# Expanding a bias table in HBM by two broadcast stores from SBUF in place of one store and 32 copies

**Profile.** The page is one execution under the profiler, slowest core; times in us unless marked ns, Lnnn a source line. Parts: engine busy times, 40 slices in busy tenths (PEclk is TensorE's granted clock), DMA queues, the critical chain, the costliest instruction groups (busy, mean ns, idle before and its releaser), DMA issues. The chain is left out here.

```text
span 2226.5 us, 41252 instructions
## 1 busy us (share of the span) xinstructions
PE 2139.3 (96%) x15404; PEld 2070.9 (93%) x15404; DVE 1164.5 (52%) x1376; ACT 740.3 (33%) x893; POOL 385.9 (17%) x505
## 2 busy tenths in 40 slices
PE   7999999999999999999999999799999799999995
PEld 5999999989999999999999999698998799999995
DVE  3444444445555445565786666464656644444433
ACT  4433333322323233333322323233333333333332
POOL 0000000021111000044661110322224400000000
PEclk9999999999999999999999999899999999999997
DMA  6566676654545566666656655777777854555543
GB/s 184 160 201 200 196 207 202 199 164 144 155 142 147 165 178 174 174 180 183 198 179 199 203 175 163 223 233 231 227 244 249 267 166 147 152 150 149 153 147 112
DMA packets 339284, 407.49 MB, mean 183 GB/s; under 512 B 17084, under 2 KB 317436, under 8 KB 338264
## 3 DMA queue, kind: packets, MB, share of 16 engines
q1 hardware_dynamic: 297336, 297.15, 45.7%
q0 software_dynamic: 25696, 87.29, 12.7%
q10 hardware_dynamic: 16192, 22.29, 2.9%
HBM read 376.66 MB, written 34.13 MB: 184 GB/s over the span
## 5 line engine op out<-in xcount | busy, mean ns | idle before, releaser
L242 PE MATMUL bank<-XH,hi 128*128 128x320 f32 (+1 forms) x4416 | 1366.2, 309 | 36.8 <-DVE lo L230 8.5
L243 PE MATMUL bank<-XL,hi 128*128 128x320 f32 (+1 forms) x4416 | 1343.5, 304 | 0.0
L244 PE MATMUL bank<-XH,lo 128*128 128x320 f32 (+1 forms) x4416 | 1343.2, 304 | 0.0
L230 DVE TENSOR_TENSOR lo<-raw,hi 128x1024 fp32r<-128x1024 f32 (+1 forms) x552 | 705.8, 1282 | 718.0 <-ACT hi L226 717.3
L226 ACT ACTIVATE hi<-raw 128x1024 fp32r<-128x1024 f32 (+1 forms) x552 | 577.7, 1052 | 936.6 <-PE bank L244 740.5
L242 PEld LDWEIGHTS bank<-XH,hi 128*128 128x128 f32 x4416 | 839.1, 190 | 47.8 <-issue 32.4
L243 PEld LDWEIGHTS bank<-XL,hi 128*128 128x128 f32 x4416 | 839.2, 190 | 2.0
L244 PEld LDWEIGHTS bank<-XH,lo 128*128 128x128 f32 x4416 | 838.4, 190 | 0.0
L1508 POOL TENSOR_TENSOR deck<-deck 128x512 f32 (+2 forms) x22 | 34.8, 1602 | 405.9 <-ACT deck L1355 405.9
L407 POOL DMA_DIRECT2D biasP<-biasD x16 | 8.6, 535 | 327.8 <-PE bank L244 327.8
L676 DVE SCALAR_TENSOR_TENSOR keep<-relu,wN,keep 128x128 f32<-128x128 f32 x64 | 23.9, 416 | 63.0 <-ACT relu L657 63.0
(11 more groups left out here) (230 smaller groups left out, 1185.4 us busy)
## 6 DMA issues: line engine op xcount, KB each, us to landing
raw<-w_in SPq DMA_DIRECT2D x416, 512.0 KB, 3.8
raw<-w_out SPq DMA_DIRECT2D x128, 512.0 KB, 3.7
deck<-cache_k POOLq DMA_DIRECT2D x64, 256.0 KB, 4.1
projT<-stg ACTq DMA_DIRECT2D x36, 320.0 KB, 2.7
keep<-cache_v POOLq DMA_DIRECT2D x40, 256.0 KB, 3.6
deck<-cache_v POOLq DMA_DIRECT2D x24, 256.0 KB, 3.3
xN<-x_prompt ACTq DMA_DIRECT2D x8, 512.0 KB, 10.4
ipg<-cache_idx_k POOLq DMA_DIRECT2D x64, 64.0 KB, 2.5
```

The costliest lines, as they stand in the source:

```text
L230: nc.vector.tensor_tensor(lo[:, slot, :, 0:width], raw[:, slot, :, 0:width], hi[:, slot, :, 0:width].bitcast(F32), ALU.subtract).then_inc( ...
L242: nc.tensor.matmul(sums, wh, XH[:, k, t0:N], start=first, stop=False)
L243: nc.tensor.matmul(sums, wh, XL[:, k, t0:N], start=False, stop=False)
L244: mm = nc.tensor.matmul(sums, wl, XH[:, k, t0:N], start=False, stop=last)
```

**Starting point.**

- median of three executions: 2228.29 us (2227.7 to 2232.92)
- the profiled execution: 2228.29 us, span 2226.5 us, mean granted clock 0.986
- TensorE matmul busy: 2139.3 us (96%)
- VectorE busy: 1164.5 us (52%)
- ScalarE busy: 740.3 us (33%)
- GpSimd busy: 385.9 us (17%)
- HBM: 376.66 MB read, 34.13 MB written

**Computes.**

```python
def t5_bucket(dist):
    max_exact = N_BUCKETS // 2
    d = jnp.maximum(dist, 0)
    df = jnp.maximum(d.astype(F32), 1.0)
    large = max_exact + (jnp.log(df / max_exact) / math.log(MAX_DISTANCE / max_exact)
                         * (N_BUCKETS - max_exact)).astype(jnp.int32)
    large = jnp.minimum(large, N_BUCKETS - 1)
    return jnp.where(d < max_exact, d, large)

def sparse_attend(q, k_sel, v_sel, sel_pos, q_pos, valid, rel_bias):
    ...
    bucket = t5_bucket(q_pos[None, :, None] - sel_pos)
    bias = rel_bias[bucket].astype(F32).reshape(B, T, K, N_KV_HEADS, R)
    logits = logits + jnp.transpose(bias, (0, 1, 3, 4, 2))
```

**Modification.** The table `biasD` in HBM goes. Two transfers read `bvec` in SBUF with a broadcast dimension and write all heads of `biasP` and of `biasS`; they are issued together as soon as `bvec` is there, and no longer wait for the matmuls of the segment "qi". The bytes written to `biasP` and `biasS` are the same.

```diff
--- before.py
+++ after.py
@@ -108,7 +108,6 @@
     wsc = dram("wsc", (1, N_S * IH))
     scores = dram("scores", (N_S, LS))
     BIAS_W = T_P + P
-    biasD = dram("biasD", (H, VEC))
     biasP = dram("biasP", (H, P * BIAS_W))
     biasS = dram("biasS", (H, T_S * (LS + T_S)))
 
@@ -400,15 +399,11 @@
                 pool.dma_start(wsc.rearrange("o (p h) -> (o p) h", h=IH), wN[0:N_S, 2, :]).then_inc(s_outA, 16)
 
                 pool.wait_ge(s_bvecc, 1)
-                pool.dma_start(biasD, bvec[:]).then_inc(s_bias, 16)
-                pool.wait_ge(s_bias, 16)
-                for h in range(H):
-                    pool.wait_ge(chunk_used, CH * (h // 2 * 2 + 2))
-                    pool.dma_start(biasP[h].rearrange("(c n) -> c n", n=BIAS_W),
-                                   biasD[h:h + 1, VEC - BIAS_W:VEC].to_broadcast([P, BIAS_W])).then_inc(s_bias, 16)
-                    pool.dma_start(biasS[h].rearrange("(c n) -> c n", n=LS + T_S),
-                                   biasD[h:h + 1, 0:LS + T_S].to_broadcast([T_S, LS + T_S])).then_inc(s_bias, 16)
-                pool.wait_ge(s_bias, 16 + 32 * H)
+                pool.dma_start(biasP.rearrange("h (c n) -> h c n", n=BIAS_W),
+                               bvec[:, VEC - BIAS_W:VEC].unsqueeze(1).to_broadcast([H, P, BIAS_W])).then_inc(s_bias, 16)
+                pool.dma_start(biasS.rearrange("h (c n) -> h c n", n=LS + T_S),
+                               bvec[:, 0:LS + T_S].unsqueeze(1).to_broadcast([H, T_S, LS + T_S])).then_inc(s_bias, 16)
+                pool.wait_ge(s_bias, 32)
                 pool.wait_ge(s_outA, 64)
 
             @block.scalar
```

**Effect.** New time over old: 1.0121, so slower.

The changed kernel takes 2255.78 us (2254.22 to 2256.75) against 2227.99 us for the kernel before: the medians lie 27.8 us apart, and the means have a ratio of 1.0121 (95% interval 1.0109 to 1.0134). The granted clock over the whole span is 0.978. The chip reads 372.99 MB of HBM instead of 376.66 MB, and that saving shows nowhere in the time.

The account below looks back on a forecast made before the run. TensorE was taken to bound the stage: 0 us gained from removing the stores, 0 from GpSimd's idle time, 1 us added by the burst (0 - 0 + 1), giving 2229 us, range 2226 to 2240.

Parts of the forecast that it names:

- TensorE bounds the stage, and taking out the 32 paced stores gains nothing: From 73 to 96 and 280 to 420 us TensorE is always busy; nothing waits for the bias stores, gain 0.
- The added cost is a burst beside the weight loads: Near 75 us, 3.6 MB asked for at once from 16 SBUF partitions beside weight chunks; expected cost 1 us.
- How long the burst lasts: Burst near 75 us: 3.6 MB lasts 12.5 us at the 295 GB/s of the x-row burst at 1754 us.
- The time that a load may take before TensorE runs dry: Weight loads are issued 20.1 us before their matmuls; the split needs 2.3 us, leaving about 17.8 us.
- a load of 16.3 us: Weight load held up for the whole burst: 12.5 + 3.8 = 16.3 us, inside 17.8, so little or no stall.
- The rival that was named, slow reads from 16 partitions: Burst at half rate: load takes 29 us, TensorE starves some 11 us, about 2239 us; chance 0.30 for any slowdown.

Follow-up runs that it names:

- four test kernels: Edits of the changed kernel: burst read from HBM, 2231.96 us; SBUF source in eight paced pieces, 2228.29; burst from 128 partitions, 2229.1; from 16 partitions lying apart, 2235.47.

**Why the prediction was wrong.**

The changed kernel is slower because its burst of 3.7 MB is read from 16 neighbouring partitions of SBUF at about 96 GB/s. For some 36 us it holds the 16 DMA engines that also bring the weights. The weight load that suffered most landed after 37.9 us, TensorE stood 22.9 us, and its clock then restarted at the lower level. With the bias vector laid out otherwise in SBUF, storing the same bytes at the same moment cost far less: read from 16 partitions eight apart the kernel took 2235.47 us, and read from 128 partitions 2229.1 us, against 2229.38 us for the kernel before.

- **TensorE bounds the stage, and taking out the 32 paced stores gains nothing: right.** From 280 to 420 us both kernels make 1169 matmuls in 140 us, and the 3.7 MB less that were read from HBM bought no time.
- **The added cost is a burst beside the weight loads: right.** The prediction saw the only price in a burst that delays weight loads. TensorE's one large new wait, 22.9 us, leads over VectorE and ScalarE to a late weight load.
- **How long the burst lasts: wrong, and this is the step that failed.** The prediction took 12.5 us for the 3.6 MB, from the 295 GB/s that all DMA moved during another burst of the kernel, which loads x rows from HBM into 128 or 64 partitions of SBUF; that rate counts the weights as well. The store of `biasP` took 36.1 us. Between 80 and 112 us the burst moved 3.08 MB, 96 GB/s, and each packet of 4.4 KB held its engine for 704 ns; these packets took 95% of the engines' time, and 421 weight packets got through instead of 5864. Read from 16 partitions eight apart a packet took 318 ns, from 128 partitions 186 ns, and from HBM 215 ns.
- **The time that a load may take before TensorE runs dry: too long by 2.8 us.** The prediction had 17.8 us: seven chunks, 20.1 us, less 2.3 us for the split of a chunk on ScalarE and VectorE. The longest load less TensorE's loss was 37.9 - 22.9 = 15.0 us in the changed kernel, 19.6 - 4.6 = 15.0 us with the partitions apart, and 15.5 - 0.6 = 14.9 us with the burst read from HBM. So the pipeline hides 15 us. The split comes off twice: SyncE loads into a slot only when the chunk four before it has been split, and the new chunk must be split as well. The late load was issued at 78.6 us, 17.5 us and not 20.1 us before TensorE ran dry at 96.1 us, and from the start of its split to its first matmul it took another 118.98 - 116.61 = 2.4 us, which leaves 15.1 us. So a load of 16.3 us, which the prediction called just inside, would have been 1.3 us outside. With the burst read from 128 partitions the longest load took 12.2 us, under 15, and TensorE lost nothing.
- **The rival that was named, slow reads from 16 partitions for about 2239 us: right in kind, too small.** It assumed half the rate, a load of 29 us and 11 us lost by TensorE, where 37.9 and 22.9 us were measured. The burst lasted about three times as long as the 12.5 us that the prediction had worked out.
- **The clock.** The prediction did not count it. The granted clock was 1.00 from 84 to 96 us, while TensorE was busy, and 0.50, the lower of the two levels, from 100 to 116 us, while it had no matmul. At the restart it was still 0.50, and matmuls began 0.21 us apart; from 122.28 us on they began 0.12 us apart:

```profile
118.98 0.58 PE L241 MATMUL bank<-XH,hi 128*128 128x256 f32 x1 [22.86 <-DVE lo L229]
...
121.71 0.41 PE L241 MATMUL bank<-XH,hi 128*128 128x256 f32 x1
121.92 0.40 PE L242 MATMUL bank<-XL,hi 128*128 128x256 f32 x1
122.14 0.30 PE L243 MATMUL bank<-XH,lo 128*128 128x256 f32 x1
122.28 0.28 PE L241 MATMUL bank<-XH,hi 128*128 128x256 f32 x1
122.39 0.28 PE L242 MATMUL bank<-XL,hi 128*128 128x256 f32 x1
```

The first line shows the wait of 22.86 us that ends, the last the full pace. Fourteen spacings from 118.98 to 122.14 us took 3.16 us instead of 14 x 0.12 = 1.68, a further 1.5 us.

The sum: 22.9 + 1.5 = 24.4 us. The trace bears it out at the next block, whose first GpSimd instruction starts at 468.2 us instead of 443.0, 25.2 us later, of which 0.7 us already stood at 74 us. That accounts for 24.5 of the 27.8 us between the medians, or of 26.4 us against 29 later executions of the kernel before (median 2229.38 us). The other 2 to 3 us appear in the later blocks, about 2 us of them between the first and the last load of bias rows, which lie 461.9 us apart in the changed kernel and 459.9 us in the kernel before. In the four test kernels they lie 460.0 to 464.2 us apart, and two of them, 463.6 us with the burst read from 128 partitions and 464.2 us with it cut into eight paced pieces, were no slower than the kernel before in their timed runs. So nothing ties this remainder to the change, and it stays open.

Which partitions the burst reads decides its rate, as the 704 and 318 ns with 16 partitions in both cases show. The page "SBUF — State Buffer" of the Trainium skill, section "Door 1: The DMA port swizzle", says that DMA bandwidth goes by how many of 16 ports the partitions reach: by its table partitions 0 to 15 lie on four ports, partitions 0, 8 to 120 on eight, and all 128 on sixteen. By its 436 GB/s for all ports, four give an estimate of 109 GB/s and eight one of 218 GB/s. The trace roughly agrees, with 96 GB/s from four and 3.69 MB in 20 us, 185 GB/s, from eight. From all 128 partitions 3.68 MB went in 13 us, 283 GB/s, beside the weight loads; what holds this so far below 436 GB/s stays open.

**What to carry to other kernels.**

A large DMA out of SBUF should have a source that is spread across the partitions; a source on a few neighbouring partitions is slow, and here it was slow at the expense of the weight queue, because its packets held the shared DMA engines. With the burst read from 128 partitions (2229.1 us), or with the slow source cut into eight pieces of 7 us that wait for weight chunks (2228.29 us), the kernel ran as before the change (2229.38 us); with this source, pacing is worth 27 us. To price a burst beside a stream, compare the longest delay it causes with what the pipeline hides, here 15 us, and take its rate from a transfer with the same source, not from the busiest one in the trace.

**What the runs showed of the hardware that had not been expected.**

A busy DMA share says little on throughput: between 80 and 112 us the engines were over 95% busy and moved 110 GB/s, while the same store from 128 partitions ran beside the weights at up to 389 GB/s in all. Slow packets of one queue starved another almost completely: 421 weight packets got through in 32 us, where 5864 had before, though each took only 46 ns. Issuing slowed too: SyncE's instructions for the loads at 81.4, 84.3 and 88.6 us took 2.2, 3.9 and 20.4 us themselves, against 0.37 us for the one at 78.6 us.
